# A two-layer encoder step on eight cores: output scaling one step later, first up weights later, and the layer 1 full bias and its exponential per head

### What is the reference?

```python
# layer 0
q, k, v = split(rmsnorm(h, g_attn[0]) @ w_a_qkv[0]); q, k = rope(q), rope(k)
p = softmax(q k^T / 8)                  # two maps per head, block-causal
o = (p[0] - lam * p[1]) @ v
h = h + (rmsnorm(o, a_subln) * (1 - lam0)) @ w_a_o
h = h + square(relu(rmsnorm(h, g_mlp[0]) @ w_ff1[0])) @ w_ff2[0]
# layer 1
k, v = split(rmsnorm(h, g_kv) @ w_kv); q = rmsnorm(h, g_attn[1]) @ w_b_q
p = softmax(q k^T / 8 + bias[clip(distance)])   # own chunk and 8 before it
h = h + (p @ v) @ w_b_o
h = h + square(relu(rmsnorm(h, g_mlp[1]) @ w_ff1[1])) @ w_ff2[1]
y = rmsnorm(h, g_final)
```

### What does the change do?

Four edits. In layer 0 a finished block is scaled, and its transpose issued, three steps after its end and not two. The load of the first up weights of layer 0 moves from the start of head 7 to 20 steps into it. That of layer 1 moves from step 1 to step 10 of head 7. In layer 1 the bias of a near step is added in two instructions, one for each head, with a semaphore after the first; the exponential is split in the same way, its first half waits for the first bias half, its second for the second.

```diff
--- before.py
+++ after.py
@@ -449,6 +449,7 @@
         g3_in, g3_done, ones1_done = [dsig("g3_in%d" % i) for i in range(2)], sig("g3_done"), sig("ones1_done")
         ckb_in, cvb_in = dsig("ckb_in"), dsig("cvb_in")
         score1_done, bias_done, exp1_done, pv1_done = sig("score1_done"), sig("bias_done"), sig("exp1_done"), sig("pv1_done")
+        bias_half = sig("bias_half")
         inv_done, on1_done = sig("inv_done"), sig("on1_done")
         o1_in = [dsig("o1_in%d" % i) for i in range(3)]
         ys_done = sig("ys_done")
@@ -474,6 +475,10 @@
         biased = [0]
         for st in L1["steps"]:
             biased.append(biased[-1] + (st["kind"] != "far"))
+
+        halved = [0]
+        for st in L1["steps"]:
+            halved.append(halved[-1] + (st["kind"] == "near"))
         k_items, v_items = L1["ki"], L1["vi"]
 
         def wait_item1_out(e, q):
@@ -531,7 +536,7 @@
                     if q == 16:
                         e.wait_ge(ext_done.sem, ext_done.at(2))
                         e.dma_start(out=e8_d, in_=e8[:]).then_inc(*e8_out.up())
-                for n in L0["done"][g - 2]:
+                for n in L0["done"][g - 3]:
                     turn_block(n)
                 if g == L0["cache_done"][7] + 1:
                     e.wait_ge(pv_done.sem, pv_done.at(L0["cache_done"][7] + 1))
@@ -703,13 +708,14 @@
                         e.wait_ge(rot_done.sem, rot_done.at(136))
                         e.wait_ge(item_done.sem, item_done.at(136))
                         e.dma_start(out=Wo[0][:, 3:8, :], in_=wao_d[:, 3:8, :]).then_inc(*wo_in[0].up())
-
-                        e.wait_ge(pv_done.sem, pv_done.at(L0["head_at"][7]))
-                        e.wait_ge(prod_done.sem, prod_done.at(136))
-                        e.dma_start(out=W1[0][0][:], in_=wff1_d[0, 0]).then_inc(*w1_in[0].up())
                 for u in range(7):
                     if g == L0["cache_done"][u] + 1:
                         load_cache(u + 1)
+                if g == L0["head_at"][7] + 20:
+
+                    e.wait_ge(pv_done.sem, pv_done.at(L0["head_at"][7] + 18))
+                    e.wait_ge(prod_done.sem, prod_done.at(136))
+                    e.dma_start(out=W1[0][0][:], in_=wff1_d[0, 0]).then_inc(*w1_in[0].up())
                 if g == L0["count"]:
 
                     e.wait_ge(pv_done.sem, pv_done.at(L0["count"]))
@@ -831,9 +837,9 @@
                 for u in range(7):
                     if g == L1["cache_done"][u] + 1:
                         load_cache1(u + 1)
-                if g == L1["head_at"][7] + 1:
-
-                    e.wait_ge(pv1_done.sem, pv1_done.at(L1["head_at"][7]))
+                if g == L1["head_at"][7] + 10:
+
+                    e.wait_ge(pv1_done.sem, pv1_done.at(L1["head_at"][7] + 8))
                     e.wait_ge(bias_done.sem, bias_done.at(biased[L1["head_at"][7]]))
                     e.wait_ge(w16_out[1].sem, w16_out[1].at(1))
                     e.dma_start(out=W1[1][0][:], in_=w1a16_d).then_inc(*w1_in[0].up())
@@ -1025,7 +1031,8 @@
                 if g in L1["head_at"]:
                     e.wait_ge(g3_done.sem, g3_done.at(st["u"] + 1))
                 if st["kind"] == "near":
-                    e.tensor_tensor(s[:, :, 0:384], s[:, :, 0:384], g3, ALU.add).then_inc(*bias_done.up())
+                    e.tensor_tensor(s[:, 0, 0:384], s[:, 0, 0:384], g3[:, 0, :], ALU.add).then_inc(*bias_half.up())
+                    e.tensor_tensor(s[:, 1, 0:384], s[:, 1, 0:384], g3[:, 1, :], ALU.add).then_inc(*bias_done.up())
                 elif st["kind"] == "mid":
                     e.tensor_tensor(s[:, :, 256:384], s[:, :, 256:384], g3[:, :, 256:384], ALU.add).then_inc(*bias_done.up())
                 elif st["kind"] == "new":
@@ -1200,13 +1207,20 @@
                     n = st["cols"]
                     if st["kind"] == "far":
                         e.wait_ge(score1_done.sem, score1_done.at(g + 1))
+                    elif st["kind"] == "near":
+                        e.wait_ge(bias_half.sem, bias_half.at(halved[g + 1]))
                     else:
                         e.wait_ge(bias_done.sem, bias_done.at(biased[g + 1]))
                     if g == 0:
                         e.wait_ge(h1_done[0].sem, h1_done[0].at(160))
                     if g >= 3:
                         e.wait_ge(pv1_done.sem, pv1_done.at(g - 2))
-                    e.activation(out=PT1[g % 3][:, :, 0:n], in_=PS[g % 2][:, :, 0:n], func=AF.Exp, scale=0.125).then_inc(*exp1_done.up())
+                    if st["kind"] == "near":
+                        e.activation(out=PT1[g % 3][:, 0, 0:n], in_=PS[g % 2][:, 0, 0:n], func=AF.Exp, scale=0.125)
+                        e.wait_ge(bias_done.sem, bias_done.at(biased[g + 1]))
+                        e.activation(out=PT1[g % 3][:, 1, 0:n], in_=PS[g % 2][:, 1, 0:n], func=AF.Exp, scale=0.125).then_inc(*exp1_done.up())
+                    else:
+                        e.activation(out=PT1[g % 3][:, :, 0:n], in_=PS[g % 2][:, :, 0:n], func=AF.Exp, scale=0.125).then_inc(*exp1_done.up())
                 for q in L1["out_items"][g]:
                     kind, a, b = L1["items"][q]
                     if kind == "K":
```

### Where does the old version spend its time?

How to read it: one execution, slowest core, us unless ns; L and a number is a source line. 1 busy time by engine, 2 the same in 40 slices (tenths; PEclk the granted TensorE clock), 3 DMA queues, 4 the chain that set the end, 5 groups by cost and what they waited for, 6 DMA issues and landing times.

```text
span 2016.6 us, 43134 instructions; the slowest of 8 cores (2002.3 to 2016.6 us)
## 1 busy us (share of the span) xinstructions
PE 1854.7 (92%) x14888; PEld 948.9 (47%) x14888; DVE 828.0 (41%) x1912; ACT 774.3 (38%) x1085; POOL 679.2 (34%) x1257
## 2 busy tenths in 40 slices
PE   4799998998698999999999999989789999999997
PEld 2455555555343444444444455545334444444443
DVE  4666776657464121111124435556463111211134
ACT  5456655565453212121133326666543111121232
POOL 6645554545123423332243011011024223233332
PEclk9999999999799999999999999999799999999999
DMA  9756666664836214224054454454442403122012
GB/s 248 124 96 113 118 115 117 119 115 91 135 77 126 58 27 84 42 42 84 1 109 69 83 117 82 78 104 98 126 106 54 84 1 63 22 43 42 1 74 104
DMA packets 215154, 171.00 MB, mean 85 GB/s; under 512 B 155584, under 2 KB 197728, under 8 KB 210272
## 3 DMA queue, kind: packets, MB, share of 16 engines
q0 software_dynamic: 12192, 82.19, 21.7%
q1 hardware_dynamic: 200304, 77.15, 18.3%
q10 hardware_dynamic: 2448, 8.91, 1.4%
HBM read 176.42 MB, written 38.30 MB: 106 GB/s over the span
## 4 chain that ended last, share of the span: by engine, by line
PE 76%; DMA 8%; DVE 5%; issue 5%; POOL 3%; ACT 1%; SPq 1%; DVEq 0%; POOLq 0%; ACTq 0%
PE ps L1398 23%; PE pf L1380 12%; PE po L1380 12%; PE po L1314 5%; PE pf L1240 4%; DMA akv<-kv 3%; PE pf L1443 3%; PE pf L1447 3%; PE pf L1454 3%; PE ps L1277 2%; DMA B<-on 2%; PE ps L1491 2%; PE po L1525 2%; PE pf L1248 2%; PE pf L1422 1%
## 5 line engine op out<-in xcount | busy, mean ns | idle before, releaser
L995 DVE TENSOR_TENSOR h<-ps,h 128x1024 f32<-128x1024 f32 x136 | 166.6, 1225 | 731.9 <-PE ps L1398 731.9
L1143 ACT ACTIVATE pt<-ps 128x1024 bf16<-128x1024 f32 (+2 forms) x312 | 299.6, 964 | 224.6 <-PE ps L1277 165.5
L1162 ACT ACTIVATE rl<-po 128x512 f32<-128x512 f32 (+1 forms) x160 | 84.8, 532 | 490.4 <-PE po L1380 484.3
L1240 PE MATMUL pf<-wqkv,A 128*128 128x384 bf16 x1088 | 229.0, 330 | 8.2 <-DVE kv L893 5.2
L744 POOL TENSOR_TENSOR h1a<-rl 128x512 bf16<-128x512 f32 (+1 forms) x160 | 147.9, 927 | 255.0 <-ACT rl L1162 253.3
L744 POOL TENSOR_TENSOR h1b<-rl 128x512 bf16<-128x512 f32 (+1 forms) x160 | 145.1, 912 | 254.7 <-ACT rl L1162 253.8
L1314 PE MATMUL po<-vx,pt 128*128 128x129 bf16 x2176 | 176.6, 223 | 37.3 <-DVE oc L903 36.7
L1209 ACT ACTIVATE pt<-ps 128x768 bf16<-128x768 f32 (+2 forms) x184 | 154.2, 866 | 96.6 <-DVE ps L1028 49.3
L1314 PEld LDWEIGHTS po<-vx,pt 128*128 128x128 bf16 x2176 | 127.2, 99 | 90.0 <-issue 85.0
L1162 ACT ACTIVATE rl<-pf 128x512 f32<-128x512 f32 (+1 forms) x160 | 85.3, 533 | 153.6 <-PE pf L1380 138.5
L1099 ACT ACTIVATE jk<-h 128x1024 bf16<-128x1024 f32 x68 | 71.8, 1056 | 154.2 <-DVE h L995 92.9
(11 more groups left out here) (141 smaller groups left out, 2514.1 us busy)
## 6 DMA issues: line engine op xcount, KB each, us to landing
akv<-kv SPq DMA_DIRECT2D x136, 128.0 KB, 3.4
y<-ys SPq DMA_DIRECT2D x17, 512.0 KB, 2.6
cv<-cavx POOLq DMA_DIRECT2D x8, 1040.0 KB, 16.7
ck<-cakt POOLq DMA_DIRECT2D x8, 1024.0 KB, 11.0
w1b<-w_ff POOLq DMA_DIRECT2D x4, 2048.0 KB, 12.6
w2b<-w_ff POOLq DMA_DIRECT2D x4, 2048.0 KB, 12.7
h<-x ACTq DMA_DIRECT2D x13, 512.0 KB, 15.1
wqkv<-w_a_qkv POOLq DMA_DIRECT2D x16, 384.0 KB, 8.5
```

The lines of the kernel that those rows point to most:

```text
L995: e.tensor_tensor(h[:, t, :], PS[k % 2][:].rearrange("p a n -> p (a n)"), h[:, t, :], ALU.add).then_inc(*hadd_done[l].up())
L1143: e.activation(out=PT[g % 3][:, :, 0:n], in_=PS[g % 2][:, :, 0:n], func=AF.Exp, scale=0.125).then_inc(*exp_done.up())
L1162: e.activation(out=RL[fc % 2][:, 0:n], in_=ring4(k)[:, 0:n], func=AF.Relu).then_inc(*relu_done[l].up())
L1240: ins = e.matmul(PF[:, q % 2, 0:384], A[:, kc, t * 128:(t + 1) * 128], W[u % 2][:, kc, :], start=(kc == 0), stop=(kc == 7))
```

### How long did it take before?

| what | value |
|---|---|
| median of three runs | 2022.24 us |
| profiled execution, its time | 2018.72 us |
| its span on the slowest core | 2016.6 us |
| TensorE busy | 1854.7 us (92%) |
| VectorE, ScalarE, GpSimd busy | 828.0, 774.3, 679.2 us |
| chain that ended last: TensorE, DMA, VectorE | 76%, 8%, 5% of the span |
| mean granted TensorE clock | 0.979 of full speed |
| stretch 90 to 520 us (layer 0 attention, heads 0 to 6 for the most part) | TensorE busy 394.87 of 430.00 us, clock 1.00 |
| stretch 520 to 545 us | TensorE busy 7.98 of 25.00 us, clock 0.67, DMA share 1.00 |
| stretch 1180 to 1440 us (layer 1 attention) | TensorE busy 232.91, ScalarE 153.57, VectorE 143.15 of 260.00 us |
| stretch 1440 to 1453 us | TensorE busy 3.44 of 13.00 us, clock 0.50, DMA share 0.98 |

### What was predicted before the run?

TensorE was taken to bound the kernel, with the edits acting where it waits in the two attentions. The terms 12 + 10 + 9 - 2 + 1 = 30 us off 2022 gave 1992 us, range 1976 to 2012.

### Faster or slower?

Change in run time: -0.59%.

| | before | changed |
|---|---|---|
| median of all runs (14 each) | 2046.16 us | 2013.38 us |
| lowest run | 2017.37 us | 2001.33 us |
| ratio changed / before | | 0.9941, 95% interval 0.9924 to 0.9959 |
| profiled execution, its time | 2018.72 us | 2001.33 us |
| its span on the slowest core | 2016.6 us | 1998.4 us |

The account below looks back on a forecast made before the run.

Parts of the forecast that it names:

- three large terms: Moved up-weight load in layer 0, 12 us; moved up-weight load in layer 1, 10 us; later scaling, 9 us.
- a way to no gain: Moved loads hit other head 7 transposes and loads, doubled instructions delay layer 1; only the scaling counts, about 2016 us.
- The up weights' loads hold the transposes that TensorE waits for: Both attentions: TensorE's 13.5 and 9.0 us waits are transposes behind up-weight loads; 10 plus 2 us clock, 9 plus 1.
- The late scaling frees VectorE: Layer 0: VectorE leaves its 53.4 us wait for GpSimd; a quarter of TensorE's 36.7 us copy wait goes, 9 us.
- It costs 2 us at the end of the last block: End of layer 0's attention: the later scaling ends the last block one step later, plus 2 us.
- The halves bring 1 us: Layer 1 near steps: chain shorter by part of 0.97 us, against a second fixed cost on two engines; minus 1 us.

### Why was the prediction right or wrong?

The prediction was 1992 us, a gain of 30 us, with a range of 1976 to 2012 us. The measured median is 2013.38 us, and by the ratio the gain is 12 us; only the direction was right. Of its three large terms two were near their size and one 4 us too large. What it missed is what the late scaling and the halves cost, some 10 us on the average core of the profiled executions (5.3 in layer 0, 4.6 in layer 1), because they moved transposes and large loads into each other. This is the main cause, and the runs show it: **with the late loads alone the kernel ran at 0.9912 of before (0.9875 to 0.9949), with all four edits at 0.9941 (0.9924 to 0.9959), and with the late scaling and the halves alone at 1.0083 (1.0015 to 1.0150), that is slower than before.** As the kernel stands these two edits take back at least what they give. The prediction also named 2016 us as a way to no gain, close to what was measured, but for another cause: there the moved loads were to bring nothing and the scaling alone to count, and in the runs the moved loads brought their gain and the scaling lost its own again. That the time came near is luck.

- *The up weights' loads hold the transposes that TensorE waits for; moved on, 12 us in layer 0 and 10 in layer 1 come back.* Right. With the loads moved and nothing else the stage at the start of head 7 shrank by 10.9 us (31.8 to 20.9) and layer 1's steps by 6.3 us (248.9 to 242.6), mean of eight cores. The second was put nearly 4 us too high, since part of the wait stays: TensorE still waited 1.0 to 3.1 us for a transpose there.
- *The late scaling frees VectorE, 9 us.* Right in heads 0 to 6: the last projection started 8.5 us earlier (509.4 to 500.9), VectorE's wait for GpSimd fell from 53.4 to 24.2 us and TensorE's for the copy from 36.7 to 24.9 (slowest core of each kernel).
- *It costs 2 us at the end of the last block and nothing else.* This step failed. The output projection of layer 0 did not get longer at all (97.6 and 97.4 us). But the start of head 7 did: with the bias whole and the scaling late, 29.3 us from the last projection to the first output projection, against 20.9 with the scaling early. With the scaling late a transpose of attention output is issued 0.3 us ahead of the load of head 7's caches, and with it early the last transpose went 1.3 us ahead. The load then stood nearly still (8 to 17 GB/s from 3 to 8 us behind its issue, against 155 to 215 with the scaling early) and its first half landed after 15.4 to 17.4 us on fourteen of sixteen cores, against 7.9 to 11.1 us on all sixteen cores of the two kernels with the scaling early. A query-key transpose, issued 9 to 11 us behind that load, held SyncE's queue for 15 to 17 us on the fourteen; with the scaling early one issued at 9 to 14 us took 1.6 to 3.5. With late scaling the output weights also follow 14.8 us behind the caches, and not after 16 to 20; that prolongs the stall and does not start it, for on two cores they came at 14.8 us as well and the transpose took 3.75 and 4.09 us. With a quarter of the caches loaded no query-key transpose was long; with a fifth of the output weights the long one lasted 8 to 11 us; with the output weights issued after the caches had landed 6 to 10 us; with the up weights close behind as well 26 to 29 us. The prediction named a load in front of transposes as the danger, but it looked only at where the moved loads would go, not at which loads would move towards each other when VectorE got faster.
- *The halves bring 1 us.* The gain may be there, but the step failed, as nothing was set against it. The steps are 1.1 to 1.4 us shorter with the halves (241.5 us) than in the two kernels that have the late loads without them (242.6 and 242.9), which is less than the cores of one kernel differ. But in the output projection of layer 1 they cost 4.6 us in the mean against the kernel before, 5.3 against the changed kernel with the bias whole (85.5 and 80.2), and 10 us on the worst cores: the load of the first down weights landed late on five, five and seven of eight cores in the three kernels that have the halves and that load at its old place, and on one, one and none in the three with the bias whole. With the load moved behind the last row it landed in under 11 us on all cores, and the projection took 74.6 us. What differs there in the traces is small: the load goes out some 0.35 us earlier against the transposes around it. The one in front of it was issued 0.31 to 0.38 us ahead with the halves and 0.63 to 0.72 us ahead without them, the one behind it follows 2.3 to 2.4 and 2.0 to 2.1 us later.
- *The sum was made for one core.* The metric is the slowest of eight. Each give-back strikes some cores and not others. Spans in the runs of the changed kernel differ between cores by 24 us in the mean (1983.0 to 2006.9), before by 17 (2001.4 to 2018.0). So the average core's 13.6 us became 11.1 us.

With the output weights issued after the caches and the down weights after the last row, and all four edits in, the two fastest runs took 1992.95 and 1997.38 us, 21 to 26 us less than the kernel before in its profiled execution (2018.72). It was the two meetings of loads and transposes that kept most of the missing gain from coming.

What stays open is why a load stands still. In the traces of all eight kernels the caches landed after more than 14 us only when a transpose had been issued 0.14 to 0.36 us ahead of them (47 of 120, and none of 320 others), and the down weights mostly then (17 of 24, against 2 of 40). So the distance from the transpose to the load is the likely link in both places. But no run changed that distance alone, and at the same 0.3 us some cores were struck and others not. The Trainium skill, "DMA: Bandwidth & Descriptors", section "Queues, rings and completion order", says that each DMA engine goes round the queues it has work for and takes a whole packet from one before it turns to the next. By that rule a transpose would have its turn beside a load; in the changed kernel's trace its issue took 16.89 us, so either the turns are very unequal or the stall lies ahead of the engines, and no run here tells which.

### What carries over to other kernels?

A wait for a transfer is a meeting of two schedules: when an edit speeds up one engine, list the loads whose issue follows from it and ask which of them now come close together, above all where a transpose comes to start a fraction of a microsecond ahead of a large load, or where a small transfer in an ordered queue sits between two large ones. Load weights behind the last small transfer that something waits for, not at the first moment when their buffer is free: the two loads moved here brought 17 us, and with a third, moved in the same way, the output projection of layer 1 took 74.5 us and not 80.9. When a transfer is late, look at how many bytes move in the microseconds before it, and not only at what it waits behind: here a load stood still before the transpose that TensorE paid for was issued. And test the edits of a bundle apart: here the two loads alone did at least as well as all four edits together.

### What did the runs show of the hardware?

- A 64 KB query-key transpose (two 128x128 blocks of 16 bits), whose issue took 1.2 us of SyncE's queue in most other places, took 15 to 17 us on fourteen of sixteen cores when it started 9 to 11 us into a load of 2 MB of caches that was followed at 14.8 us by 1.3 MB of weights, and everything behind it in that queue waited. Its length followed the loads: 8 to 11 us with the second load small, 26 to 29 us with 2 MB more behind it.
- A 2 MB load issued by GpSimd 0.14 to 0.36 us behind a transpose on SyncE's queue landed late in 47 of 120 cases, its first half after 14.6 to 17.6 us. With any other distance it was at most 13.8 us, in 320 cases. Where it was late in the changed kernel, the DMA engines had moved 8 to 17 GB/s from 3 to 8 us behind its issue, and 187 and 188 GB/s where it was not.
- A load of the same size (the down weights of layer 1) landed in the changed kernel after 9.7 to 10.4 us on three cores and after 14.3 to 20.5 us on five, next to the same row transposes in one execution.
- After the wait for the transpose in layer 0 TensorE's first matmuls ran at half speed: six took 2.72 us in the kernel before and in the changed one, and 1.29 us a few microseconds later. In the 5 us before them, in which TensorE did nothing, the granted clock was 0.50 of full speed, 1.2 of 2.4 GHz.
